# Projecting undivided tokens in the odd mixer, and a new split of the convolution's taps

## The edit

`ffn0` becomes a raw norm. Slots 0 to 2 of the odd mixer's input project centred tokens times the gain (two more columns carry the shift), and their results are divided by the deviation and shifted when they are moved. Beside that the whole tokens are still made, in two halves, and their high and low parts go to another tile (`g_hi`, `g_lo` from `KD` on), which slots 3 to 9 read. The forget gate's product moves from ahead of slot 3 to between its halves. TensorE does 20 taps of tile 2 and GpSimd 20 of tile 3, so VectorE does 11 of each. Counters, an unneeded semaphore and the places of two column loads are adapted; those hunks are left out.

```diff
@@ -33,8 +33,8 @@
 FH = 8
 FD = 64
 TAPS = 31
-POOL_TAPS = 18
-PE_TAPS = 18
+POOL_TAPS = 20
+PE_TAPS = 20
 DIAGONALS = PE_TAPS // 2
 WINDOWS = (2, 4, 8, 16)
@@ -122,7 +122,9 @@
          "ffn1": (KD, True, False, True)}
 
 
-RAW = ("rms1", "rmsf", "mix0", "mix1")
+RAW = ("rms1", "rmsf", "mix0", "ffn0", "mix1")
+RAW_ODIN = 3
+CHUNKS = {"ffn0": 2}
 PAIRS = (0, 4, 6, 2)
 
 
...
@@ -981,7 +985,10 @@
                 raw_project(N_FFI, f"ffi{l}", f"mix{l}", S("ffi_moved"), N_FFI * l)
                 accumulate(N_FFO, f"ffo{l}", (g_hi, g_lo),
                            lambda c, t: pe.wait_ge(S("ffi_split"), N_FFI * l + c + 1))
-                norm(f"ffn{l}", True)
+                if l:
+                    norm("ffn1", True)
+                else:
+                    centring("ffn0")
 
             feed_forward(0)
@@ -1001,20 +1008,34 @@
                     .then_inc(S("forget_done"), 1)
 
             def odd_in(t, u, s, half):
-                if half == 0 and t >= 2:
-                    pe.wait_ge(S("odin_moved"), t - 1)
+                if t < RAW_ODIN:
+                    if half == 0 and t == 1:
+                        grouped_sum(sq, S("norm_squares"), since("squares", "ffn0"), 1)
+                    for k in range(4 * half, 4 * half + 4):
+                        if t == 0:
+                            pe.wait_ge(S("norm_split"), since("split", "ffn0") + k + 1)
+                        if t == 1 and k == 2:
+                            fold_groups("ffn0", 1, raw_var, S("norm_var"))
+                        for b in range(2):
+                            last = triple(ps[:, PAIRS[t] + b, 0:SEQ + 2], [a[:, s, k, b * P:(b + 1) * P] for a in wide_tiles],
+                                          [a[:, k, 0:SEQ + 2] for a in x_both], k == 0, k == KD - 1)
+                    return last
+                if half == 0:
+                    pe.wait_ge(S("odin_moved"), 1 if t < RAW_ODIN + 2 else t - 1)
+                if half == 1 and t == RAW_ODIN:
+                    forget()
                 if half == 1 and t == N_ODIN - 1:
                     for hd in range(2):
                         attend(hd)
                         turn(hd + 2)
+                if t == RAW_ODIN:
+                    pe.wait_ge(S("norm_split"), since("split", "ffn0") + KD + half + 1)
                 for k in range(4 * half, 4 * half + 4):
-                    if t == 0:
-                        pe.wait_ge(S("norm_split"), since("split", "ffn0") + k + 1)
                     for b in range(2):
                         w = [a[:, s, k, b * P:(b + 1) * P] for a in wide_tiles]
-                        x = [a[:, k, :] for a in (x_hi, x_lo)]
+                        x = [a[:, KD + k, :] for a in (g_hi, g_lo)]
                         if t >= 8:
-                            w, x = [a[:, k, b * P:(b + 1) * P] for a in (x_hi, x_lo)], \
+                            w, x = [a[:, KD + k, b * P:(b + 1) * P] for a in (g_hi, g_lo)], \
                                 [a[:, s, k, :] for a in wide_tiles]
                         last = triple(ps[:, t % 2, b * SEQ:(b + 1) * SEQ], w, x, k == 0 and b == 0, k == KD - 1)
                 return last
@@ -1067,8 +1088,6 @@
                 last.then_inc(S("taps_summed"), 1)
 
             for t in range(N_ODIN):
-                if t == 3:
-                    forget()
                 if t == 4:
                     fold_forget()
                 slot(STARTS["odin"], odd_in, t, t)
@@ -1537,18 +1556,35 @@
                             do(X[:, k, :], X[:, k, :], ACT.Identity, bias=vcol(f"mix_b{l}", k))\
                                 .then_inc(S("norm_out"), 1)
                 units(N_FFI, f"ffi{l}", gating)
+                if l == 0:
+                    round_shift(vcol("ffn_b0", 0, KD))
                 units(N_FFO, f"ffo{l}")
-                norm(f"ffn{l}", lambda k: vcol(f"ffn_b{l}", k), split=l == 0)
+                if l:
+                    norm("ffn1", lambda k: vcol("ffn_b1", k), split=False)
 
             feed_forward(0)
-
-            round_shift(vcol("mix_b1", 0, KD))
+            split_raw("ffn0", "odin", lambda k: vcol("ffn_g0", k))
+
+            def whole_tokens(n):
+
+                act.wait_ge(S("norm_scaled"), since("scaled", "ffn0") + n + 1)
+                for k in range(4 * n, 4 * n + 4):
+                    do(X[:, k, :], sq[:, k, :], ACT.Identity, scale=vcol("ffn_g0", k), bias=vcol("ffn_b0", k))\
+                        .then_inc(S("norm_out"), 1)
+                act.wait_ge(S("norm_out"), since("out", "ffn0") + (n + 1) * KD // 2)
+                do(g_hi[:, KD + 4 * n:KD + 4 * n + 4, :], X[:, 4 * n:4 * n + 4, :], ACT.Copy)\
+                    .then_inc(S("norm_hi"), 1)
 
             def move_odin(t):
                 act.wait_ge(S("slot_done"), STARTS["odin"] + t + 1)
                 if t < 4:
                     if t >= 2:
                         act.wait_ge(S("odin_moved"), t - 1)
+                    if t < RAW_ODIN:
+                        act.wait_ge(S("raw_scaled"), N_FIN + N_FFI + t + 1)
+                        do(gate[:, t % 2, :], odd_product(t)[:, 1, :], ACT.Sigmoid, bias=shift_of[:, t, 1:2])\
+                            .then_inc(S("glu_ready"), 1)
+                        return
                     do(gate[:, t % 2, :], ps[:, t % 2, SEQ:2 * SEQ], ACT.Sigmoid).then_inc(S("glu_ready"), 1)
                     return
                 if t == 4:
@@ -1600,8 +1636,18 @@
                 if t == 3:
                     act.wait_ge(S("forget_done"), 1)
                     do(logit[:, 0, 0, :], ps[:, 4, 0:SEQ], ACT.Copy).then_inc(S("forget_moved"), 1)
-                hi(STARTS["odin"] + t + 2)
-                move_odin(t)
+                hi(STARTS["odin"] + t + 2, halves=(1,) if t == 1 else (0, 1))
+                if t == 0:
+                    raw_root("ffn0")
+                if t != 1:
+                    move_odin(t)
+                if t == 0:
+                    whole_tokens(0)
+                    hi(STARTS["odin"] + 3, halves=(0,))
+                    move_odin(1)
+                    whole_tokens(1)
+                if t == 3:
+                    round_shift(vcol("mix_b1", 0, KD))
                 if t in (2, 3):
                     for k in range((t - 2) * DIAGONALS, (t - 1) * DIAGONALS):
                         last = do(diagonal(k), ident, ACT.Copy, scale=vcol("dw_w", k * KH + 2))
@@ -2393,10 +2439,15 @@
                             v.scalar_tensor_tensor(X[:, k, :], X[:, k, :], vcol(f"mix_g{l}", k), rstd[:, 0:SEQ],
                                                    ALU.mult, ALU.mult).then_inc(S("norm_scaled"), 1)
                 units(N_FFI, f"ffi{l}", gating)
+                if l == 0:
+                    rest_of_shift(2, vcol("ffn_b0", 0, KD))
                 units(N_FFO, f"ffo{l}")
-                residual(f"ffn{l}", f"ffo{l}", 3 + 2 * l, scaled_term)
-                norm(f"ffn{l}", lambda k: vcol(f"ffn_g{l}", k), True, bias=lambda k: vcol(f"ffn_b{l}", k),
-                     split=l == 0, late=STARTS[after[f"ffo{l}"]] + 1)
+                if l == 0:
+                    dve.wait_ge(S("norm_out"), since("out", "mix0") + KD)
+                    raw_norm("ffn0", "ffo0", 3, scaled_term, lambda k: vcol("ffn_g0", k))
+                else:
+                    residual("ffn1", "ffo1", 5, scaled_term)
+                    norm("ffn1", lambda k: vcol("ffn_g1", k), True, split=False)
 
             feed_forward(0)
 
@@ -2406,10 +2457,33 @@
             for g in (2, 3):
                 chain.join()
                 chain.step(v.tensor_tensor(fold_forgets[:, :], fold_forgets[:, :], ident[:, 32 * g:32 * g + FH], ALU.add))
-            rest_of_shift(2, vcol("mix_b1", 0, KD))
+
+            def odd_raw(t):
+
+                dve.wait_ge(S("slot_done"), STARTS["odin"] + t + 1)
+                if t >= 2:
+                    dve.wait_ge(S("odin_moved"), t - 1)
+                raw_shift(t, PAIRS[t])
+                raw_product(odd_product(t), PAIRS[t]).then_inc(S("raw_scaled"), 1)
+
+            def whole_scaled(n):
+                k = slice(4 * n, 4 * n + 4)
+                v.tensor_tensor(sq[:, k, :], X[:, k, :], wide(rstd[:, 0:SEQ], 4), ALU.mult)\
+                    .then_inc(S("norm_scaled"), 1)
+
+            def whole_rest(n):
+                dve.wait_ge(S("norm_hi"), since("hi", "ffn0") + KD + n + 1)
+                k = slice(4 * n, 4 * n + 4)
+                at = slice(KD + 4 * n, KD + 4 * n + 4)
+                v.tensor_tensor(g_lo[:, at, :], X[:, k, :], g_hi[:, at, :], ALU.subtract)\
+                    .then_inc(S("norm_split"), 1)
 
             def gated_unit(t):
                 dve.wait_ge(S("glu_ready"), t + 1)
+                if t < RAW_ODIN:
+                    v.scalar_tensor_tensor(pad_a[:, t, 32:], odd_product(t)[:, 0, :], shift_of[:, t, 0:1],
+                                           gate[:, t % 2, :], ALU.add, ALU.mult).then_inc(S("odin_moved"), 1)
+                    return
```

(39 more changed lines are left out.)

## What the kernel has to compute

```python
def second_block(x, ...):
    for layer in range(DEPTH):
        i = layer // 2
        if layer % 2 == 0:
            mix = even_mixer(...)
        else:
            mix = odd_mixer(...)
        x = layer_norm(ALPHA * x + mix, ln_mix_g[layer], ln_mix_b[layer])
        x = layer_norm(ALPHA * x + swiglu(x, ffn_w_in[layer], ffn_w_out[layer]),
                       ln_ffn_g[layer], ln_ffn_b[layer])

def odd_mixer(x, w_in, forget_b, dw_w, dw_b, cn_g, cn_b, w_out):
    p = x @ w_in
    q, k, v = ...
    log_f = jax.nn.log_sigmoid((p[..., 3 * D_C:3 * D_C + H_C] + forget_b).astype(jnp.float32))
    y_c = forgetting_attention(q, k, v, log_f).reshape(bsz, s, D_C)
    y_d = conformer_conv(p[..., 3 * D_C + H_C:], dw_w, dw_b, cn_g, cn_b)
    return jnp.concatenate([y_c, y_d], axis=-1) @ w_out

def conformer_conv(p_d, dw_w, dw_b, cn_g, cn_b):
    h = p_d[..., :D_D] * jax.nn.sigmoid(p_d[..., D_D:])
    h = causal_dwconv(h, dw_w) + dw_b
    h = layer_norm(h, cn_g, cn_b)
    return jax.nn.silu(h)
```

## The kernel as it stood

| what | value |
| --- | --- |
| median of three runs | 1223.81 us (1223.03 to 1224.64) |
| the profiled execution: its own time | 1226.05 us |
| the profiled execution: its span | 1224.1 us |
| mean granted TensorE clock | 0.991 |
| TensorE (PE) busy | 1185.0 us, 97% |
| VectorE (DVE) busy | 860.9 us, 70% |
| ScalarE (ACT) busy | 615.9 us, 50% |
| GpSimd (POOL) busy | 147.1 us, 12% |
| one half slot's `w_lo` on DVE, 128x1024 (L1760) | 1251 ns |
| one division of a raw product on DVE, 128x512 (L2201) | 681 ns |

### Its profile

One profiled execution on the slowest core, in us unless ns is written; L12 is line 12 of the kernel. 1 busy time (PEld: TensorE's weight loads), 2 busy tenths in 40 slices (PEclk: granted clock), 3 DMA queues, 4 the chain that ended last, 5 costly groups with the idle time before them and its releaser, 6 DMA issues.

```text
span 1224.1 us, 22938 instructions
## 1 busy us (share of the span) xinstructions
PE 1185.0 (97%) x9272; PEld 1103.1 (90%) x9272; DVE 860.9 (70%) x1443; ACT 615.9 (50%) x1002; POOL 147.1 (12%) x115
## 2 busy tenths in 40 slices
PE   6999999999999999999999899999989999999996
PEld 3777888888888999999999899999989998999996
DVE  5795884468789767656498687674479967866644
ACT  4432654467564455652453544453466765445433
POOL 0000000000000000003001313210007930222000
PEclk8999999999999999999999999999999999999999
DMA  9856412333222356442544345455433233545540
GB/s 386 346 196 257 157 69 70 113 128 138 103 104 104 138 179 217 170 138 70 180 175 161 139 174 205 172 189 189 173 107 135 104 115 128 199 178 181 197 172 35
DMA packets 28900, 195.59 MB, mean 160 GB/s; under 512 B 3464, under 2 KB 3728, under 8 KB 6416
## 3 DMA queue, kind: packets, MB, share of 16 engines
q1 hardware_dynamic: 27776, 191.90, 43.6%
q10 hardware_dynamic: 1040, 2.50, 0.6%
HBM read 193.33 MB, written 1.05 MB: 159 GB/s over the span
## 4 chain that ended last, share of the span: by engine, by line
PE 86%; DVE 5%; ACT 4%; DMA 2%; issue 1%; POOL 1%; SPq 0%; ACTq 0%; DVEq 0%
PE ps L489 25%; PE ps L490 24%; PE ps L491 24%; PE ps L840 2%; PE ps L514 2%; DMA ada_room<-in_weights 1%; PE ps L532 1%; DVE w_lo L1757 1%; PE ps L827 1%; PE ps L660 1%; DVE w_lo L1760 1%; DMA ring<-in_weights 1%; ACT x_hi L1455 1%; PE ps L1065 1%; PE ps L719 1%
## 5 line engine op out<-in xcount | busy, mean ns | idle before, releaser
L1151 ACT ACTIVATE w_hi<-ring 128x1024 fp32r<-128x1024 f32 x284 | 294.9, 1056 | 290.8 <-PE ps L491 202.5
L1760 DVE TENSOR_TENSOR w_lo<-ring,w_hi 128x1024 fp32r<-128x1024 f32 x266 | 327.7, 1251 | 154.5 <-ACT w_hi L1151 147.7
L489 PE MATMUL ps<-x_hi,w_hi 128*128 128x258 f32 (+1 forms) x1216 | 347.4, 286 | 7.6 <-DVE x_lo L2140 4.1
L490 PE MATMUL ps<-x_lo,w_hi 128*128 128x258 f32 (+1 forms) x1216 | 344.8, 284 | 0.0
L491 PE MATMUL ps<-x_hi,w_lo 128*128 128x258 f32 (+1 forms) x1216 | 344.4, 283 | 0.0
L489 PEld LDWEIGHTS ps<-x_hi,w_hi 128*128 128x128 f32 x1216 | 231.7, 191 | 11.6 <-issue 11.4
L490 PEld LDWEIGHTS ps<-x_lo,w_hi 128*128 128x128 f32 x1216 | 232.1, 191 | 0.1
L491 PEld LDWEIGHTS ps<-x_hi,w_lo 128*128 128x128 f32 x1216 | 231.6, 190 | 0.0
L489 PE MATMUL ps<-g_hi,w_hi 128*128 128x256 f32 x608 | 171.2, 282 | 4.8 <-ACT logit L1570 1.5
L490 PE MATMUL ps<-g_lo,w_hi 128*128 128x256 f32 x608 | 170.3, 280 | 0.0
L491 PE MATMUL ps<-g_hi,w_lo 128*128 128x256 f32 x608 | 170.3, 280 | 0.0
(11 more groups left out here) (377 smaller groups left out, 1942.2 us busy)
## 6 DMA issues: line engine op xcount, KB each, us to landing
ring<-in_weights SPq DMA_DIRECT2D x148, 1024.0 KB, 4.8
o_sb<-in_weights SPq DMA_DIRECT2D x10, 1024.0 KB, 7.2
ada_room<-in_weights SPq DMA_DIRECT2D x10, 1024.0 KB, 8.6
ring<-in_weights SPq DMA_DIRECT2D x8, 512.0 KB, 4.2
ring<-in_weights SPq DMA_DIRECT2D x8, 448.0 KB
V<-in_weights SPq DMA_DIRECT2D x3, 1024.0 KB, 24.8
dft<-in_dft ACTq DMA_DIRECT2D x1, 1026.0 KB, 7.4
X<-in_x SPq DMA_DIRECT2D x1, 1024.0 KB, 5.0
```

The costliest lines, as they stand in the source:

```text
L489: mm(dst, w_h, x_h, start=start, stop=False, skip_group_check=True)
L490: mm(dst, w_h, x_l, start=False, stop=False, skip_group_check=True)
L1151: do(w_hi[:, q % 2, part], ring[:, q % RING, part], ACT.Copy).then_inc(S("hi_ready"), 1)
L1760: v.tensor_tensor(w_lo[:, q % 2, part], ring[:, q % RING, part], w_hi[:, q % 2, part], ALU.subtract).then_inc(S("lo_ready"), 1)
```

## On the chip

The edit hardly moved the run time (+0.22%).

Measured together, the changed kernel takes 1227.45 us against 1224.09 us (medians of 12 runs each); the ratio is 1.0022 with a 95% interval of 1.0012 to 1.0031, that is 1.5 to 3.8 us slower.

What follows compares the result with a forecast made beforehand. TensorE, then VectorE, was taken to bound the kernel, with GpSimd's share deciding at the mixer's end. GpSimd's 3.8 us less VectorE's 1 us saved gave about 3 us later: 1223.8 + 3.0 = 1226.8 us, between 1222.0 and 1230.0.

Steps and rivals of the forecast that it cites:

- TensorE starts 7.9 us earlier: From the norm behind the first feed-forward to the input projection: TensorE's first product can start about 7.9 us earlier.
- VectorE's added work ahead of the fourth tile's gate: Odd mixer, ahead of the third tile's gate in the prediction's words: about 7.5 us added, using up TensorE's earlier start.
- the forecast's own terms, 7.5 us of new work less 3.8 of old: VectorE gets products, passes and copies, about 7.5 us, and loses eight scalings of 0.48 us, 3.8 us in all.
- TensorE's waits for weight remainders: Input projection: with the earlier start used up, TensorE waits for weight remainders in slots 5 and 6; no size given.
- GpSimd ends 3.8 us later for two taps: End of the mixer, fourth tile: two more taps cost GpSimd 2 x 1.9 = 3.8 us, as it starts no earlier.
- VectorE arrives 1 us sooner, waits, and GpSimd's share decides alone: Fourth tile's hand-over: VectorE comes 1 us sooner, waits for GpSimd, then saves 1 us of the tile's taps.
- Two more taps on TensorE cost about 0.4 us: Odd mixer: two added taps take about 0.4 us from TensorE's earlier start; TensorE alone would gain 6 us.
- The other side: Fourth tile's gate reached 4 us or more earlier: GpSimd's 20 taps end where 18 did, about 1221.5 us; faster 0.22.

## Looking back

### Why the prediction came out, and which of its steps failed

**The time.** Forecast was 3.0 us more, 1226.8 us; measured was a ratio of 1.0022, and 3.02 us more in the two profiles inside the changed stage, which reaches from the last residual term ahead of the changed norm to the mean's sums of the next norm. The main cause of the outcome is the new split of the taps, 20 instead of 18 of a tile's 31 on TensorE and on GpSimd: with the raw norm kept and both taps put back to 18 the kernel took 1224.49 us, 1.0003 of before, and with the old norm kept and 20 taps on both engines 1226.55 us, 1.0014 of before, its stage 3.32 us longer. Of the steps that led to the number, two were wrong, and a third came out though its sum doesn't carry it. Times in the sentences below are counted from the start of the stage, and those in the lines from the start of the profile.

**TensorE starts 7.9 us earlier.** Right: from the residual's end to the first product it is 3.64 us instead of 11.51, so 7.87 us.

**VectorE's added work ahead of the fourth tile's gate (the product with a sigmoid, with which that tile's taps can start) uses that up, and its taps go on within 1 us of where they stood.** Right in size: the gate opened 0.55 us later. But the forecast's own terms, 7.5 us of new work less 3.8 of old, leave about half of the 7.9 us, and VectorE's busy time up to the gate grew by only 3.30 us, from 33.35 to 36.65. Part of the rest is seen at the first tile's gate, in VectorE's timeline of the kernel before:

```profile
906.83 0.42 DVE L2413 TENSOR_TENSOR pad_a<-gate,ps 128x256 f32<-128x256 f32 x1 [0.28 <-ACT gate L1552]
```

and of the changed kernel:

```profile
899.93 0.48 DVE L2484 SCALAR_TENSOR_TENSOR pad_a<-gated,shift_of,gate 128x256 f32<-128x256 f32 x1 [0.78 <-ACT gate L1585]
```

That gate came at 23.21 us before and at 18.83 after, only 4.38 earlier, and at 18.84 with next to no whole tokens made: the reciprocal (1.76 us), which stood ahead of the first product, now stands behind it, and a division (0.61 us) with it. Another 3.5 us are the whole tokens (scaled and shifted, as the later slots still read them): made for only 8 of 256 columns, with 18 and 18 taps, the fourth gate opened 3.51 us earlier and the kernel was 0.26% faster than before. The step named VectorE alone; the chain of waits shows ScalarE's part too, 1.98 us for four tiles of whole tokens and 1.07 for their high parts. Which of the two engines would give back how much stays open. TensorE's waits for weight remainders, which the forecast put into the input's slots 5 and 6, stood in slot 3 (1.48 and 1.30 us); ahead of slot 5 it waited 2.32 us for the gate itself.

**GpSimd ends 3.8 us later for two taps.** Right: 3.73 us.

**VectorE arrives 1 us sooner, waits, and GpSimd's share decides alone.** Wrong. VectorE was free for the fourth tile at 96.10 us, 2.0 later than before, and waited only 1.69 us. The forecast booked VectorE's two saved taps of the third tile as time won, but behind them it waits for TensorE's logits (0.80, 0.60 and 0.24 us, where it had no such wait before) and ScalarE's exponentials (2.2 us in all, 1.8 before). With GpSimd kept at 20 taps and TensorE put back to 18, VectorE was free at 94.99 us, 1.11 sooner, although it then had those two taps to do itself. And with GpSimd put back to 18 taps and TensorE kept at 20 the stage still lasted 129.80 us, as long as with 20 on both: another chain ends as late.

**Two more taps on TensorE cost about 0.4 us, and that only against TensorE's head start.** Wrong in size and place; this is the step that missed the second chain. TensorE makes its taps in two bursts, of nine taps each before and of ten after. The first burst in the chain of waits of the kernel before:

```profile
939.05 3.89 PE ps L1065 x18
```

and of the changed kernel:

```profile
937.00 4.32 PE ps L1086 x20
```

So the two added taps cost 0.86 us, on the way to the attention that VectorE and ScalarE wait for. Further on the first half slot of the output projection took longer, as TensorE's timeline shows by its first product and by what follows it, in the kernel before:

```profile
978.70 0.38 PE L489 MATMUL ps<-g_hi,w_hi 128*128 128x256 f32 x1 [1.47 <-ACT logit L1570]
...
981.65 0.59 PE L1055 MATMUL ps<-probT,vtok 128*128 128x256 f32 x2
```

and in the changed kernel:

```profile
978.20 0.41 PE L493 MATMUL ps<-g_hi,w_hi 128*128 128x256 f32 x1 [2.02 <-ACT logit L1606]
...
982.67 0.59 PE L1076 MATMUL ps<-probT,vtok 128*128 128x256 f32 x2
```

Up to the mean's sums of the convolution's norm TensorE lost 3.54 us (from 102.81 to 106.35 us). Of these, 0.47 had been lost up to the first burst of taps, 0.86 are the taps, 0.56 is a pair of weight remainders on VectorE that took 2.90 us instead of 2.34, and about 1.5 are that half slot, 4.47 us instead of 2.95, most of it at half the granted clock. That the clock falls goes with 20 taps on TensorE in every profile; that the longer wait ahead of it makes it fall is what these profiles suggest, and no run changed the wait by itself.

**Both chains end together.** The chain of waits and VectorE's timeline of the changed kernel show it at the centring of the convolution's norm. TensorE's sums, from the chain of waits:

```profile
987.62 1.74 PE ps L518 x8
...
989.38 0.43 DVE acc L2634
```

VectorE, which carries GpSimd's delay:

```profile
988.06 1.23 DVE L1806 TENSOR_TENSOR w_lo<-ring,w_hi 128x1024 fp32r<-128x1024 f32 x1
989.38 0.75 DVE L2634 TENSOR_TENSOR acc<-acc,ps 128x256 f32<-128x256 f32 x2
```

By these lines TensorE is done at 989.36 and VectorE at 989.29, 0.07 us apart. The centring starts at 105.13 us in the kernel before; with the raw norm it starts at 105.63 with 18 taps on both, 107.82 with 20 on GpSimd alone, 108.33 with 20 on TensorE alone and 108.28 with 20 on both. GpSimd's chain alone does cost nearly what was forecast: with TensorE at 18 and GpSimd at 20 taps the stage was 2.67 us longer than before and the kernel took 1.0014 of before. But it was one of two, and that the sum held with the other left out is luck: the chain that the forecast didn't price happened to end with the one that it did.

**The other side: a fourth gate 4 us or more earlier would let GpSimd's 20 taps end where 18 did and 20 taps pay, about 1221.5 us.** Its reason fell, though its 4 us were not reached. With the whole tokens made for 8 of 256 columns and 20 and 20 taps the gate opened 2.95 us earlier than before, and GpSimd's 20 taps did end where 18 had, at 94.33 us against 94.03. The kernel took 1223.21 us, 0.9982 of before, close to the time named; but that came from the work left out and not from the taps, for with 18 and 18 it took 1221.16, and its stage was 2.73 us shorter.

### What to carry to other kernels

When work is shifted from one engine to two others, price each of the two chains to the point where they meet, not only the one that looks full; undoing one of them shows nothing when the other ends as late, so undo both and then each. A head start of one engine is worth what the next engine in the chain can pass on: here 7.9 us of TensorE became nothing, 3.5 of them because ScalarE and VectorE were given the whole tokens to make ahead of the same gate, and 3.5 already before the first gate, where the chain runs through the norm's reciprocal, which had only moved behind the product. And a saving counts only from the last wait behind which it lies.

### What the runs showed of the hardware

A slightly longer pause of TensorE went with a much larger loss: 0.3 to 0.7 us more of waiting with 1.3 to 1.6 us more for the next 24 matmuls. Where the output projection began after a wait of 2.0 to 2.1 us, the granted clock stood at 0.50, the 1.2 GHz level, for about 3 us; after waits of 1.4 to 1.7 us it stayed at 1.00, 2.4 GHz. This is no bound for a wait: at the next norm of the kernel before, waits of 0.56 and 1.74 us stood close together, and the granted clock behind them was 0.56 from 1015 to 1018 us. The Trainium skill, "TensorE: Matmul & The Clock Gate", section "HAM oscillation — how this bites in real kernels", says that a wait between bursts can make the gate throttle again, so that the next burst starts at the low clock; the profiles agree, with 9 matmuls in 1.5 us behind the longer waits against 14 or 15 behind the shorter.

The timelines suggest that GpSimd and VectorE slow each other by how their instructions fall; no run parts this from other causes. One tap's product took GpSimd 10.26 us beside dense VectorE work, and the next three 0.93 to 1.09, as its timeline in the kernel before shows:

```profile
939.02 10.26 POOL L1730 TENSOR_SCALAR gated<-pad_a,vec 128x256 f32<-128x256 f32 x1
949.36 0.74 POOL L1733 TENSOR_TENSOR acc<-acc,gated 128x256 f32<-128x256 f32 x1
950.07 0.93 POOL L1730 TENSOR_SCALAR gated<-pad_a,vec 128x256 f32<-128x256 f32 x1
```

It may also be VectorE that is held up. The remainders ahead of the output projection took 2.34 us while a product on GpSimd took 2.98, and 2.90 us while GpSimd's product took 1.90. VectorE's timeline of the kernel before:

```profile
969.77 2.34 DVE L1760 TENSOR_TENSOR w_lo<-ring,w_hi 128x1024 fp32r<-128x1024 f32 x2
```

and of the changed kernel:

```profile
968.62 2.90 DVE L1806 TENSOR_TENSOR w_lo<-ring,w_hi 128x1024 fp32r<-128x1024 f32 x2
```

The Trainium skill, "SBUF — State Buffer", section "Who interferes with whom", describes a port pair that these two engines share under an exclusive lock, where the order of issue decides which of them blocks. That a shift in time changes which of the two is slow agrees with it.
